# Attention's score product for the maximum: the mask product over the two outer key tiles, the middle key tile in a product of its own

### What is the reference?

```python
WINDOW = BLOCK = 128; HEAD_DIM = 64; N_Q_HEADS = 8; N_KV_HEADS = 2
# a block of 128 queries sees three key blocks (before, own, after) and 256 context keys
kwpos = jnp.concatenate([kpos[:-2], kpos[1:-1], kpos[2:]], axis=1)
valid = ((jnp.abs(qpos[:, :, None] - kwpos[:, None, :]) <= WINDOW)
         & (kwpos >= 0)[:, None, :] & (kwpos < l)[:, None, :])
s_win = jnp.where(valid, einsum(q, kw) * scale, NEG_INF)
s_ctx = einsum(q, kc) * scale
m = maximum(sink, max(s_win), max(s_ctx))
p = exp(s - m); denom = exp(sink - m) + sum(p)
```

### What was edited?

The mask is added only over the outer key tiles: both products of the window's accumulation read and write a view of the 384 columns that steps over the middle tile. The middle tile's scores come from a third product, with no mask. At the first and last tile of the sequence the window has two key tiles, and the view is the one outer tile.

```diff
                 if nw:
                     pe.wait_ge(at("identb"))
                     pe.wait_ge(at("mask"))
-                    pe.e.matmul(win, identb, maskt[:, moff:moff + nw], start=True, stop=False)
-                    pe.e.matmul(win, q, kd[h // 4][:, kt[0] * 128:kt[0] * 128 + nw], start=False, stop=True)
+                    three = lambda t, c0: t[:, c0:c0 + nw].rearrange("p (a b) -> p a b", b=128)
+                    mid = [m is None for m in mk[:nw // 128]].index(True)
+                    side = slice(0, 3, 2) if nw == 384 else slice(1 - mid, 2 - mid)
+                    wv, kv = three(win, 0), three(kd[h // 4], kt[0] * 128)
+                    pe.e.matmul(wv[:, side], identb, three(maskt, moff)[:, side], start=True, stop=False)
+                    pe.e.matmul(wv[:, side], q, kv[:, side], start=False, stop=True)
+                    pe.e.matmul(wv[:, mid], q, kv[:, mid], start=True, stop=True)
                 i = pe.e.matmul(ctx, q, kd[h // 4][:, L:L + LC], start=True, stop=True)
```

### What does the profiler show before the change?

One profiled execution on the slowest core, in us unless ns is written; L12 is line 12 of the kernel. 1 busy time (PEld: TensorE's weight loads), 2 busy tenths in 40 slices (PEclk: granted clock), 3 DMA queues, 4 the chain that ended last, 5 costly groups with the idle time before them and its releaser, 6 DMA issues.

```text
span 3871.1 us, 52628 instructions; the slowest of 8 cores (3834.6 to 3871.1 us)
## 1 busy us (share of the span) xinstructions
PE 3028.8 (78%) x17112; PEld 1527.9 (39%) x17394; DVE 1838.0 (47%) x2632; ACT 1645.3 (43%) x2556; POOL 691.6 (18%) x641
## 2 busy tenths in 40 slices
PE   3999674474999978888859996626859999688886
PEld 2445542232444444444434455413324444344442
DVE  2343333332554447777634435313324454677673
ACT  2555563001333326555526556620013333477775
POOL 0101000002211212222201010000022221234434
PEclk8999887687999989999979998867979999899998
DMA  8433576888323242533363327667773322412332
GB/s 156 142 105 112 131 176 162 205 264 211 91 91 104 76 89 92 146 95 101 118 158 124 127 94 162 172 150 224 259 172 104 104 77 66 120 45 68 129 109 87
DMA packets 331928, 504.96 MB, mean 130 GB/s; under 512 B 62864, under 2 KB 171664, under 8 KB 331152
## 3 DMA queue, kind: packets, MB, share of 16 engines
q1 hardware_dynamic: 273232, 352.93, 30.2%
q0 software_dynamic: 58432, 148.65, 16.0%
HBM read 376.99 MB, written 166.20 MB: 140 GB/s over the span
## 4 chain that ended last, share of the span: by engine, by line
PE 57%; DMA 13%; DVE 8%; issue 8%; SPq 4%; POOL 4%; ACT 4%; another core or an unknown queue 0%; DVEq 0%; POOLq 0%; ACTq 0%
PE ps L382 29%; PE ps L1628 5%; PE ps L943 4%; POOL arena L1134 3%; PE ps L1595 3%; DMA arena<-win 3%; PE ps L1584 3%; SPq L690 2%; DMA xres<-X 2%; PE ps L1566 2%; DMA arena<-sC 2%; DVE arena L1748 2%; SPq L708 2%; PE ps L1567 2%; DVE arena L1265 1%
## 5 line engine op out<-in xcount | busy, mean ns | idle before, releaser
L382 PE MATMUL ps<-arena 128*128 128x512 bf16 (+1 forms) x6444 | 1407.3, 377 | 11.6 <-DVE fwc L566 3.8
L382 PEld LDWEIGHTS ps<-arena 128*128 128x128 bf16 x6576 | 652.3, 99 | 727.2 <-issue 48.2
L1720 ACT ACTIVATE arena<-ps 128x512 bf16<-128x512 f32 x640 | 377.8, 597 | 290.6 <-PE ps L1584 273.6
L1748 DVE TENSOR_REDUCE arena<-ps 128x1 f32<-128x640 f32 (+2 forms) x528 | 413.6, 802 | 111.6 <-PE ps L1568 97.5
L307 ACT ACTIVATE arena<-X 128x4096 bf16<-128x4096 f32 (+1 forms) x36 | 123.4, 3426 | 697.0 <-DMA X<-xres 632.8
L1584 PE MATMUL ps<-arena 128*128 128x512 bf16 x640 | 248.0, 387 | 79.5 <-DVE arena L1758 25.1
L943 PE MATMUL ps<-arena 128*128 128x512 bf16 (+1 forms) x1130 | 256.2, 389 | 49.1 <-DMA arena<-sC 42.2
L1628 PE MATMUL ps<-arena 128*128 128x512 bf16 (+1 forms) x1067 | 235.1, 373 | 2.7 <-DVE arena L1733 0.6
L794 PE MATMUL ps<-arena 128*128 128x256 bf16 (+1 forms) x1440 | 185.3, 285 | 43.4 <-DMA X<-pqd 25.5
L1595 PE MATMUL ps<-arena 128*128 128x512 bf16 x593 | 186.2, 382 | 34.1 <-DVE arena L1758 33.3
L1566 PE MATMUL ps<-mask_s,identb_s 128*128 128x384 bf16 (+1 forms) x512 | 168.8, 330 | 54.4 <-DMA arena<-sD 27.7
(11 more groups left out here) (138 smaller groups left out, 3656.8 us busy)
## 6 DMA issues: line engine op xcount, KB each, us to landing
X<-xres SPq DMA_DIRECT2D x48, 2048.0 KB, 10.3
xres<-X SPq DMA_DIRECT2D x24, 2048.0 KB, 8.9
X<-xin SPq DMA_DIRECT2D x16, 2048.0 KB, 11.2
arena<-win POOLq DMA_DIRECT2D x10, 2048.0 KB, 43.7
pqd<-arena POOLq DMA_DIRECT2D x68, 256.0 KB, 2.7
sA<-arena POOLq DMA_DIRECT2D x32, 512.0 KB, 3.5
sB<-arena POOLq DMA_DIRECT2D x32, 512.0 KB, 3.8
X<-pqd SPq DMA_DIRECT2D x32, 512.0 KB, 9.3
```

The source lines that it names most:

```text
L382: i = pe.e.matmul(out[:, :nt], Win[:, c, m * 128:(m + 1) * 128], h[:, c, :nt], start=c == 0, stop=c == KC - 1)
L1720: act.e.activation(pT[s % 2][:, i, :], rbank("st", s, i), AF.Exp).then_inc(*inc("act_done", "P", l, s, i))
L1748: dve.e.reduce_max(acc[g % 2][:, h:h + 1], unit(g, h)[0], AX.X, negate=True).then_inc(*inc("dve_done", "mx", l, g, h))
```

### How long did it take before?

| | |
|---|---|
| time of the profiled execution | 3872.24 us |
| its span, slowest core | 3871.1 us (the eight: 3834.6 to 3871.1) |
| TensorE busy | 3028.8 us, 78% |
| VectorE busy | 1838.0 us, 47% |
| ScalarE busy | 1645.3 us, 43% |
| L1566 mask product | x512, mean 330 ns, 168.8 us busy |
| L1567 window's scores | x512, mean 332 ns, 169.9 us busy |
| L1568 context's scores | x528, mean 281 ns, 148.1 us busy |
| L1748 maximum, VectorE | x528, mean 802 ns, 413.6 us busy |

### What did the forecast say?

The prediction took TensorE's stream of products as the main bound. Of 23 to 27 us saved over 512 units, 15 to 22 us would be kept, from 3866 us to 3848 us, range 3828 to 3950 us.

### What happened to the run time?

The kernel needs nearly the same time, 0.35% less.

| | before | after |
|---|---|---|
| median of 13 runs each | 4025.00 us | 3932.59 us |
| lowest run | 3865.95 us | 3853.93 us |
| ratio, executions at the lower clock left out | | 0.9965, 95% interval 0.9948 to 0.9981 |
| first attention layer, mean of 8 cores | 484.3 us | 474.8 us |
| second attention layer | 477.3 us | 471.0 us |

The account below looks back on a forecast made before the run.

Parts of the forecast that it names:

- The price of a product: In a score unit, TensorE products cost by columns: two strided of 256 (0.11 us each), one of 128 (0.056 us).
- The strongest way to the other side: Stepped view keeps the 384-column pace or extra weights do not hide: 0.056 us more per unit, 29 us, about 3895 us.
- The sum: Score products on TensorE: 0.276 us in place of 0.32 us, or 0.053 us less by columns; 23 to 27 us over 512 units.
- The step that failed: At tile boundaries the chain passes VectorE and ScalarE, TensorE waits longer; 15 to 22 us kept, 0.4 to 0.6%.
- The sign that was overread: In the attention profile, VectorE idles 36.9 us of 390 us for scores, given with TensorE's products as the main bound.
- The time: Whole kernel: 3848 us from the lowest timed run, 3866 us; chance of staying within 2% 0.93.

### Why was the prediction right in direction and too high in size?

**What made it faster.** The mask product's columns over the middle key tile, 128 of the 1024 columns that TensorE works through for one tile and one head (a unit) with three key tiles, were taken away in 512 units, and that alone gave the measured 0.35% (0.9965, interval 0.9948 to 0.9981). A kernel with the new three-way split but the mask over all three tiles took 484.0 and 477.1 us in the two attention layers, against 484.3 and 477.3 us before the change; with the mask cut to the outer tiles they took 474.8 and 471.0 us.

**The price of a product.** The prediction said that a product is paid by its columns, stepped view or not, and that one of 128 columns with weights of its own costs 0.056 us. This held. In the chain the unit's parts went from 0.16, 0.16 and 0.11 us to 0.11, 0.11, 0.06 and 0.11 us. The Trainium skill, page "TensorE: Matmul & The Clock Gate", section "Wait — 56ns, not 53.3ns?", gives N / 2.4 + 2.5 ns between products at the full clock; by that, as an estimate, the unit goes from 434 to 383 ns. The trace agrees with it to the 0.01 us that it prints: the parts add up to 0.43 and 0.39 us. The strongest way to the other side, a stepped view at the old pace or weights that do not hide (3895 us), did not happen.

**The sum.** 23 to 27 us of products were forecast. With TensorE's busy time in the layers down from 420.1 to 407.1 us and from 403.1 to 390.8 us (the second on four cores), 25.3 us went. This held too.

**The step that failed: what is lost, and where.** The prediction kept 15 to 22 us and put the loss at tile boundaries, where the chain goes through VectorE and ScalarE. Measured are 13.5 us over the whole kernel (by the interval 7 to 20 us) and 15.8 us (9.5 + 6.3) over the two layers: 0.24 of the 0.41 to 0.43 us of a tile in the first layer, 0.19 us in the second. The saving is some 5 us smaller than the 18 us of the forecast, though the interval reaches into the forecast's 15 to 22 us; what the runs show clearly is that the place of the loss was wrong. In the first layer nothing is lost at the boundaries: from the last addition of the output projection to the first maximum a tile of the first layer fell by the unit's full 0.05 us (1.81 to 1.76 us), and from the last maximum to the next such addition it stayed at 5.46 and 5.47 us, with no score unit in it. It is lost inside the tile. There VectorE has a run of three maxima, the two gates of an older tile and three maxima, 6.3 us with two pauses of 0.12 us. A unit that VectorE waits for gives back its 0.05 us in full, which five of eight do; one that is done while VectorE is still busy gives back nothing, and so it is with three of eight. Between the first maximum and the seventh 0.14 us of six units' 0.31 arrive. In the second layer four of eight arrive, as the first two are hidden behind ScalarE's exponential: the product that waits for it starts 3.05 us after the addition in the kernel before and in the changed one. Only this part, at the start of a tile and on ScalarE, lies near where the prediction put it.

**What shows it.** With the mask product left out altogether, 40.6 of 80 us arrived, 0.81 us of a first-layer tile, again five of its eight units at 0.16 us. With VectorE's maximum cut to 32 columns and its gates to a quarter, without and with the change, the first layer took 422.5 and 410.4 us: 12.1 us and 0.37 us a tile arrive, in place of 9.5 us and 0.24 us. Relieving VectorE only in part did not show this: with the maximum over 256 columns the gain was 0.27 us a tile, with short gates beside it 0.28 us, because the changed kernel's chain still went through VectorE's maximum, gates and maximum each time. VectorE was the larger lever all along: the maximum over 256 columns in place of 640 took 53 us from the two layers by itself, over three times the 15.8 us of the change.

**The sign that was overread.** The prediction took VectorE's 36.9 us of waiting for TensorE, in 390 us, as a sign that TensorE's stream is the bound. In a tile of the first layer those waits stand for the most part in front of the first, seventh and eighth maximum (0.47, 0.26 and 0.26 us) and say nothing of the units behind which VectorE does not wait. In the other direction the same kernel showed TensorE waiting 23.8 us for the gates in the second layer, and after the change 25.9 us. TensorE's waits for the exponentials rose from 15.9 to 18.8 us in that layer. Core 0, before the change, 3284.1 to 3760.8 us:

```profile
PE ps L1595 <- DVE arena L1758: 23.8, 29, 0.9
PE ps L1584 <- ACT arena L1720: 15.9, 25, 0.7
```

Core 0, after it, 3356.1 to 3826.1 us:

```profile
PE ps L1600 <- DVE arena L1763: 25.9, 29, 1.0
PE ps L1589 <- ACT arena L1725: 18.8, 25, 0.8
```

**The time.** 3848 us was forecast as the time of the likeliest case. It was counted from 3866 us, the lowest run before the change, and lies below the lowest of 13 runs after it (3853.93 us); the median is 3932.59 us. The base was the end of the distribution, not its middle, and the 18 us taken off it were some 5 us too many. Set against the median before, 3966.64 us of three runs, it read as a gain of 3%, where its own sum said 0.5%.

**What stays open.** In the second layer 0.28 us a tile arrive even with VectorE relieved most. That the rest is ScalarE's is read from the traces, where the product that waits for the exponential starts 3.05 or 3.06 us after the addition in every kernel; no run took ScalarE's work away. In the first layer 0.04 to 0.06 us a tile are still missing with VectorE relieved most, and what holds them was not tested.

### What carries over to other kernels?

Where two engines hand work to each other through two buffers, look at the second engine's timeline over one period, instruction by instruction, before pricing a saving on the first. A piece of the first engine's work gives back all of its saving where the second engine waits for it, if only for 0.12 us, and nothing where the second engine is still busy: here five of eight pieces in one layer and four of eight in the other. A long wait at one place of the period says nothing of the pieces elsewhere in it. To test such a cause, relieve the second engine until the chain no longer touches it; half a relief left the answer nearly where it was (0.24, 0.27, 0.28, then 0.37 us a tile).

### What did the runs show of the hardware?

In the first attention layer three groups of 64 modulation products, two columns each, stand between tiles. TensorE's clock fell behind some of these groups and not behind others of the same execution, though each took about 1.7 us at a granted clock of 1.00. In the kernel before, core 0, the stretch behind the first group was granted 0.53, near the 1.2 GHz level, and the one behind the second 1.00 (columns: stretch, its length in us, busy us and count of TensorE, weight loads, VectorE, ScalarE, GpSimd, then granted clock, DMA share, GB/s):

```profile
1524.10:1525.80 1.70, 1.70 (x65) 1.70 (x66) 0.34 (x1) 0.00 (x0) 0.00 (x0) 1.00 0.00 0
1525.90:1529.30 3.40, 3.40 (x13) 1.73 (x12) 2.00 (x4) 1.79 (x3) 1.09 (x1) 0.53 0.00 0
...
1661.55:1663.29 1.74, 1.74 (x65) 1.69 (x66) 0.34 (x1) 0.00 (x0) 0.00 (x0) 1.00 0.06 14
1663.30:1667.00 3.70, 3.36 (x19) 1.55 (x18) 3.17 (x6) 2.71 (x5) 1.09 (x1) 1.00 0.98 282
```

The tile with the first group took 17.8 us and that with the second 16.7 us. Why one fell and the other did not is open. Such tiles are part of a layer's length and not of the median tile, which is why the tile's median carries the comparison.
